# A decoder trunk on one core: where the norm vectors are waited for, the order of transposes and products at a norm, and the order of a stage's first products

**Trace summary.** How to read it: one execution, slowest core, us unless ns; L and a number is a source line. 1 busy time by engine, 2 the same in 40 slices (tenths; PEclk the granted TensorE clock), 3 DMA queues, 4 the chain that set the end, 5 groups by cost and what they waited for, 6 DMA issues and landing times.

```text
span 1458.2 us, 18393 instructions
## 1 busy us (share of the span) xinstructions
PE 1420.9 (97%) x7665; PEld 1209.2 (83%) x7670; DVE 1138.3 (78%) x895; ACT 902.3 (62%) x632; POOL 30.4 (2%) x36
## 2 busy tenths in 40 slices
PE   8999999999998999999999999999999999999995
PEld 7988999979976788888888888888888888888884
DVE  3676544574467898888898889889889888888887
ACT  4334333434353677777777777777777777777773
POOL 1000000000000000000000000000000000000000
PEclk9999999999999999999999999999999999999997
DMA  9755555545532799999999999999999999999991
GB/s 330 263 173 173 173 188 187 181 150 188 174 116 87 256 362 384 382 395 391 376 377 388 382 367 388 385 357 386 385 352 395 388 376 373 388 377 361 395 394 38
DMA packets 209939, 444.25 MB, mean 305 GB/s; under 512 B 7068, under 2 KB 54580, under 8 KB 209828
## 3 DMA queue, kind: packets, MB, share of 16 engines
q1 hardware_dynamic: 205668, 427.01, 80.7%
q0 software_dynamic: 4192, 16.16, 3.8%
HBM read 436.32 MB, written 7.86 MB: 305 GB/s over the span
## 4 chain that ended last, share of the span: by engine, by line
PE 92%; DVE 5%; DMA 1%; issue 1%; ACT 0%; DVEq 0%; SPq 0%; POOL 0%; POOLq 0%; ACTq 0%
PE ps L481 29%; PE ps L483 29%; PE ps L482 29%; PE ps L771 2%; PE ps L641 1%; PE ps L650 1%; PE ps L665 1%; DVE tok L1074 1%; DVE stats L1057 1%; DVE tok L1069 1%; DMA raw<-in_a_w_in_dram 1%; PE ps L739 0%; DMA gb<-in_ln_b_dram 0%; DVE wl L1039 0%; DVE arena L1135 0%
## 5 line engine op out<-in xcount | busy, mean ns | idle before, releaser
L1039 DVE TENSOR_TENSOR wl<-raw,wh 128x2048 fp32r<-128x2048 f32 x357 | 816.4, 2291 | 256.1 <-ACT wh L849 255.6
L849 ACT CAST wh<-raw 128x2048 fp32r<-128x2048 f32 x357 | 682.1, 1914 | 338.8 <-PE ps L483 335.2
L481 PE MATMUL ps<-wh,parts 128*128 128x512 f32 x1480 | 585.0, 395 | 2.7 <-DVE parts L1224 1.3
L483 PE MATMUL ps<-wh,parts 128*128 128x512 f32 x1480 | 577.6, 390 | 0.0
L482 PE MATMUL ps<-wl,parts 128*128 128x512 f32 x1480 | 576.8, 390 | 0.0
L481 PEld LDWEIGHTS ps<-wh,parts 128*128 128x128 f32 x1480 | 278.2, 188 | 62.2 <-DVE wl L1039 3.7
L483 PEld LDWEIGHTS ps<-wh,parts 128*128 128x128 f32 x1480 | 278.0, 188 | 59.4
L482 PEld LDWEIGHTS ps<-wl,parts 128*128 128x128 f32 x1480 | 278.4, 188 | 55.5
L481 PE MATMUL ps<-chh,wh 128*128 128x256 f32 x736 | 210.7, 286 | 4.3 <-DVE wl L1039 3.9
L482 PE MATMUL ps<-chl,wh 128*128 128x256 f32 x736 | 209.9, 285 | 0.0
L483 PE MATMUL ps<-chh,wl 128*128 128x256 f32 x736 | 209.8, 285 | 0.0
(11 more groups left out here) (170 smaller groups left out, 507.4 us busy)
## 6 DMA issues: line engine op xcount, KB each, us to landing
raw<-in_moe_w_gate_dram SPq DMA_DIRECT2D x104, 1024.0 KB, 7.8
raw<-in_moe_w_up_dram SPq DMA_DIRECT2D x96, 1024.0 KB, 7.8
raw<-in_moe_w_down_dram SPq DMA_DIRECT2D x88, 1024.0 KB, 7.7
arena<-in_moe_w_down_dram SPq DMA_DIRECT2D x24, 1024.0 KB, 7.7
arena<-in_moe_w_up_dram SPq DMA_DIRECT2D x16, 1024.0 KB, 7.9
raw<-in_a_w_in_dram SPq DMA_DIRECT2D x12, 1024.0 KB, 12.6
raw<-in_kv_w_dram SPq DMA_DIRECT2D x12, 1024.0 KB, 5.2
raw<-in_ffn_w_gate_dram SPq DMA_DIRECT2D x11, 1024.0 KB, 5.3
```

Source lines behind the costliest of these rows:

```text
L481: pe.matmul(out, sh, mh, start=start, stop=False)
L483: return pe.matmul(out, sl, mh, start=False, stop=stop)
L849: act.copy(wh[:, phase.split(k), :], phase.raw(k)).then_inc(high_ok, 1)
L1039: dve.tensor_tensor(wl[:, s, :], phase.raw(k), wh[:, s, :].bitcast(F32), ALU.subtract).then_inc(low_ok, 1)
```

**Timings so far.**

- time, median of 3: 1459.68 us
- profiled execution: time, span: 1459.96 us, 1458.2 us
- TensorE busy: 1420.9 us, 97%
- VectorE busy: 1138.3 us, 78%
- ScalarE busy: 902.3 us, 62%
- TensorE in the chain that ended last: 92%
- VectorE in that chain: 5%
- first norm: transposes of tile 1 end, first product behind the warm-up starts: 118.06 us, 118.10 us
- first expert: third and last warm-up product starts in the chain, then the first product: 486.01 us (x3, 0.65 us), 486.66 us
- products at half clock behind the second norm: 313.47 to 316.80 us

**Task.**

```python
def layer_norm(x, g, b):
    mu = jnp.mean(xf, axis=-1, keepdims=True)
    var = jnp.mean(jnp.square(xf - mu), axis=-1, keepdims=True)
    y = (xf - mu) * lax.rsqrt(var + LN_EPS) * g + b
...
for l in range(DEPTH):                       # DEPTH = 2
    mix = short_conv_mixer(...) if l < N_A_LAYERS else dilated_mixer(...)
    x = layer_norm(ALPHA * x + mix, ln_g[l, 0], ln_b[l, 0])
    ff = swiglu(...) if l % 2 == 0 else moe_swiglu(...)
    x = layer_norm(ALPHA * x + ff, ln_g[l, 1], ln_b[l, 1])
```

**Modification.**

`residual` no longer waits for the norm vectors ahead of its first sum; the wait stands ahead of `normalise`, behind the first tile's statistics. In `last_rows` only the first half of tile 0 is transposed ahead of the last products of (1, 1); its second half is transposed behind them. In the first piece of a stage that follows a norm the bank is zeroed by a product with zeros, then for each half of the channels all products with the high part of the channels come first (behind a wait for the high part alone) and those with the low part after them. The first piece of the first expert does the same with its gathered rows, without zeroing.

```diff
--- before.py
+++ after.py
@@ -493,12 +493,29 @@
 
                 for q, n in enumerate(places):
                     hi, lo = (as_cols(w) for w in piece(phase, n, rnd))
+                    if stage is not None and q == 0:
+                        pe.matmul(ps[:, bank, :], zero[:, 0:P], zero[:], start=True, stop=False)
+                        for h in range(HALF):
+                            for low in range(2):
+                                if low:
+                                    pe.wait_ge(ch_low, HALF * TT * stage + TT * (h + 1))
+                                else:
+                                    pe.wait_ge(ch_high, HALF * TT * stage + TT + h + 1)
+                                for i in range(QI // P):
+                                    o = banks(bank, 2)[:, i * SEQ:(i + 1) * SEQ]
+                                    c = slice(i * P, (i + 1) * P)
+                                    for k in range(h * KD // HALF, (h + 1) * KD // HALF):
+                                        if low:
+                                            last = pe.matmul(o, hi[:, k, c], chl[:, k, :], start=False, stop=(k == KD - 1 and i == 1))
+                                        else:
+                                            pe.matmul(o, hi[:, k, c], chh[:, k, :], start=False, stop=False)
+                                            pe.matmul(o, lo[:, k, c], chh[:, k, :], start=False, stop=False)
+                        last.then_inc(pieces, 1)
+                        continue
                     for i in range(QI // P):
                         o = banks(bank, 2)[:, (2 * q + i) * SEQ:(2 * q + i + 1) * SEQ]
                         c = slice(i * P, (i + 1) * P)
                         for k in range(KD):
-                            if stage is not None and (q, i) == (0, 0) and k % (KD // HALF) == 0:
-                                pe.wait_ge(ch_low, HALF * TT * stage + TT * (k * HALF // KD + 1))
                             last = product(o, (hi[:, k, c], lo[:, k, c]), (chh[:, k, :], chl[:, k, :]),
                                            k == 0, k == KD - 1)
                     last.then_inc(pieces, 1)
@@ -529,7 +546,7 @@
                             if len(ws) <= q:
                                 ws.append([as_rows(a) for a in piece(phase, m)])
                             if (t, h, q) == (TT - 1, HALF - 1, 1):
-                                turn_normalised(n, 0)
+                                turn_half(n, 0, 0)
                             for i in range(2):
                                 last = rows_part(ws[q], [a[:, first + 2 * q + i, :] for a in stationary], i, t, h,
                                                  start and q == 0 and i == 0, q == 1 and i == 1)
@@ -537,11 +554,15 @@
                                 last.then_inc(pieces, 1)
                         if (t, h) != (TT - 1, HALF - 1):
                             last.then_inc(mix_part, 1)
+                turn_half(n, 0, 1)
+
+            def turn_half(n, t, h):
+                pe.wait_ge(norm_ok, HALF * (TT * n + t) + h + 1)
+                turn_stream(t, h)
 
             def turn_normalised(n, t):
                 for h in range(HALF):
-                    pe.wait_ge(norm_ok, HALF * (TT * n + t) + h + 1)
-                    turn_stream(t, h)
+                    turn_half(n, t, h)
 
 
             pe.wait_ge(const_set, 1)
@@ -755,9 +776,17 @@
                     for q in range(2):
                         if isinstance(j, int) and j == 0 and (c, part) == (0, 0):
                             if q == 0:
+                                hi, lo = (as_deep(w) for w in piece(expert_w, 0, 0))
+                                pe.wait_ge(half_high, 1)
+                                for k in range(KD // 2):
+                                    pe.matmul(ps[:, 0, :], xeh[:, k, :], hi[:, k, :], start=(k == 0), stop=False)
+                                    pe.matmul(ps[:, 0, :], xeh[:, k, :], lo[:, k, :], start=False, stop=False)
                                 pe.wait_ge(half_ok, 1)
-                            else:
-                                pe.wait_ge(xe_ok, 1)
+                                for k in range(KD // 2):
+                                    last = pe.matmul(ps[:, 0, :], xel[:, k, :], hi[:, k, :], start=False, stop=False)
+                                last.then_inc(pieces, 1)
+                                continue
+                            pe.wait_ge(xe_ok, 1)
                         hi, lo = (as_deep(w) for w in piece(expert_w, AT[("gate", "up")[part], c] + q, j))
                         for i in range(KD // 2):
                             k = q * (KD // 2) + i
@@ -1078,7 +1107,6 @@
 
                 if n:
                     dve.wait_ge(norm_ok, HALF * TT * n)
-                dve.wait_ge(gb_in, 32 * (n + 1))
                 for t in range(TT):
                     for h in range(HALF):
                         if (t, h) == (TT - 1, HALF - 1):
@@ -1094,6 +1122,7 @@
                                                             in1=ps[:, 4 + 2 * t + h, :], op0=ALU.mult, op1=ALU.add))
                         last = half_rows(t, h)
                     variance(t, last)
+                    dve.wait_ge(gb_in, 32 * (n + 1))
                     normalise(n, t)
                 if n < 2:
                     low_channels(n + 1, 1, 0)
```

**Effect.** New time over old: 0.9965, so close to no change.

The changed kernel takes 1454.56 us (median of 8 runs, 1453.91 to 1454.95) against 1459.71 us before (8 runs, 1458.09 to 1460.36): 5.15 us less, a ratio of 0.9965 with a 95% interval of 0.9956 to 0.9973. The forecast was 1455.6 us, range 1453.6 to 1457.8. The profiled execution took 1454.44 us with a span of 1452.8 us, 5.4 us shorter than that of before.

A forecast was written before the change was run, and what follows sets the result against it. TensorE was taken to bound the kernel, with 92% of the span by the chain of waits. The sum was 1459.7 - 4.3 + 0.4 - 0.4 = 1455.4, plus 0.2 for small waits: 1455.6 us, range 1453.6 to 1457.8.

The forecast's parts named there:

- the step that missed: TensorE's clock after each norm: if idle time makes it fall, the gain is eaten, 1461 us; chance of slower 0.03.
- What the wait is worth in the third norm: Third residual, after attention: without the wait for the norm vectors the last sum moves from 469.99 to 465.7, 4.3 us.
- The half-clock stretch: Third norm, kernel before: TensorE's clock fell for 4.3 us around 467; its last six products ran at half clock.
- Routing and experts follow: Behind the third norm: routing and experts follow the last sum, which moves 4.3 us earlier.
- The first two norms: First two residuals: reordering is worth little, 0.2 us each, since VectorE's own low-part work ends only at 112.17.
- The high-first pieces: First product of a stage after a norm: no wait to take away, nothing gained; zeroing product costs 0.2 us, twice.
- the first expert's start: First expert: its start follows the warm-up products, so nothing is gained there.

The follow-up runs named there:

- the first three experiments: Only the wait moved, against the kernel before: 1455.15 us; wait put back into the full change: 1456.75 us; full change without the high-first order: 1453.91 us.
- the later experiments: Against the kernel before: nine products with zeros during the third norm's wait, 1457.14 us; only the transposes split, 1455.9 us; four more warm-up products behind the second norm, 1457.35 us.

**Why the prediction was right, and the step that missed.**

**The main cause.** The kernel got faster because VectorE no longer stood before its first sum of the third norm until the norm vectors had landed, though the sum doesn't use them: in that norm the last sum started 4.03 us earlier, of the 5.4 us between the two spans. With that wait alone moved the kernel took 1455.15 us, 4.5 us under before; with it put back into the full change 1456.75 us, 2.2 us over the full change. The second cause is the split of tile 0's transposes around TensorE's last six products, so that these products no longer stand behind the normalising of the second half. With the split alone the kernel took 1455.9 us, 3.5 us under before (1459.36 beside it), though VectorE still waited for the vectors. The gains overlap and don't add up to the 5.15 us: in the profiles with either alone, the last six products of the third norm no longer ran at half clock, 1.3 us that can be saved only once (and that one execution of the old code in that norm saved as well). Besides, in the profile with the wait alone moved 0.8 us came from a clock that rose earlier at the program's start, and in the one with the split alone 1.5 us from a full clock behind the second norm. With the split in place, the wait is worth 2.0 to 2.2 us; with the wait moved, the split is worth up to 1.2 us (1455.15 to 1453.91 us, both without the high-first order).

**What the wait is worth in the third norm.** The prediction said that the last residual sum of that norm would start 4.3 us earlier: VectorE 2.75 us earlier at the normalising, and TensorE no longer at half clock when the last six products come. In the trace the sum starts 12.57 us behind the stage's first product instead of 16.60, 4.03 us less. The vectors had landed by the normalising, as forecast, 0.9 us ahead of it. The normalising came 7.57 us behind the first product where 7.2 had been forecast; each sum starts a little later than the products' count says. The step held, the size was 0.3 us too large. The runs split it: with TensorE kept busy by products with zeros during the wait, the distance was 15.30 us, and in another run of the old code that happened to keep its clock 15.24 us, so 1.3 us of the 4.0 are the half clock behind an idle time. Moving the wait takes 2.4 us of the rest (to 12.89 us with the wait alone moved) and splitting the transposes 0.3 us more. In the other order the shares are different: the split alone gave 14.62 us, 0.6 us of the rest, and moving the wait 2.1 us more. The half-clock stretch that the prediction put at 4.3 us around 467 us lasted 3.4 us (granted clock 0.83 from 464 to 474 us); the six products in it take 0.43 us each instead of 0.23, as the sum had it.

**Routing and experts follow.** The prediction said that nothing behind the norm takes the gain back. The experts did follow: rows that stood 5.1 us earlier at the first expert stand 5.1 us earlier at the end of the last. But between them and the norm 0.8 us was lost, as the clock fell to half for about 3.4 us over the warm-up products and the transposes of the second tile. The sum had no term for that.

**The first two norms.** Forecast were 0.2 us each, since VectorE's low part and not TensorE would be last; measured 0.3 us each, and the last sum does start right behind the low part (111.43 and 0.67 us, then 112.02, 0.08 us ahead of the end of its row, which the forecast did not count).

**The high-first pieces.** The prediction said that they gain nothing and cost a product with zeros, 0.2 us in each of two stages. The traces show 0.16 us each, and without this order the kernel took 1453.91 us, 0.65 us less, of which these pieces explain 0.3 us; whether the rest is the order's or the clock's isn't settled. It also said that the first expert's start gains nothing; its first product comes 5.13 us earlier (481.18 against 486.31) where the gather ahead of it came 5.14 us earlier (477.07 against 482.21).

**The step that missed** is the one that, outside the third norm, treated the clock as a danger only. The prediction left the products at half clock behind the second norm, 313.47 to 316.80 us, as they were, and counted a change of the clock there only toward slower. They ran at full clock after, which gave 1.5 us, more than the 1.0 us between the forecast and the result. Whether the changed order did this stays open. All four profiles with the split transposes have a full clock there; of the four without, two have it at half and two at full, one of these with four more warm-up products and one with the very instructions of before. So the 1.5 us is a gain of the profiled execution which no run ties to the change for certain. The Trainium skill states in "TensorE: Matmul & The Clock Gate", "What's actually happening", for the start of a kernel, that the point of the transition varies and that the same kernel ran a different number of slow products in different runs. The traces agree in kind, in the middle of a kernel: the same order gave both levels behind the second norm. The clock was read at half or full (0.50 or 1.00 in slices of 1 us, apart from those in which it changed), as that section says of its two levels.

The likeliest time was 1.0 us too high, and that it was so near is partly luck, since misses of opposite sign offset each other: the clock behind the second norm (1.5) and the last combining products (0.3) came on top, the 0.8 and the 0.3 of the third norm went off, and small terms make up the rest.

**What to carry to other kernels.**

Put a wait for data directly ahead of the first instruction that reads it. Read it off the trace by the idle time of an engine that names a DMA of something which the next instruction doesn't touch. In a stretch where TensorE goes idle, count a wait twice, once as the time and once as the products behind it at half clock, and count the second as something that happens in some executions only. Two changes that shorten the same wait, as the moved wait and the split do here (4.5 and 3.5 us alone), are not to be added up; and before splitting an order of products to hide a wait, look whether the first product waits at all.

**What the runs showed of the hardware.**

- A fall of TensorE's clock depended on the execution and not on the instructions alone: after 1.92 us of idle time in the third norm (transposes, six products) the clock fell in the kernel before, after 1.86 us in front of the same instructions it stayed full in the kernel with more warm-ups behind the second norm. In the changed kernel it fell in the same norm without more than 0.69 us of idle time just ahead.
- Kernels in which VectorE waits for the norm vectors scatter more: 5.8 us between the lowest and the highest run of the kernel before beside the first three experiments, 1.6, 3.3, 3.8 and 4.6 us in four others, against 0.9 to 1.2 us in the three without the wait (6 to 8 runs each, against 11 to 19). The vectors' landing varied: the idle time ahead of the first sum was 4.65, 4.09, 4.67, 4.30 and 4.62 us in five profiles, where the code there was the same. The scatter goes with the granted clock: of the 19 runs beside the first three experiments the four fastest (1456.4 to 1457.1 us) had a mean clock of 0.993 to 0.995 over the program and the four slowest (1461.2 to 1462.2 us) 0.990 to 0.991. In the runs of before beside the later experiments the relation is looser (1459.8 us at 0.989, 1459.2 at 0.993), so the clock isn't all of it. Which part the vectors' landing has wasn't tried.
- A piece of 48 products over 256 columns took 0.16 us more in the high-first order with its product with zeros than in the plain order.
